# The state's addition in a decay recurrence: from VectorE to an identity product on TensorE

**Profile.** The page is one execution under the profiler, slowest core; times in us unless marked ns, Lnnn a source line. Parts: engine busy times, 40 slices in busy tenths (PEclk is TensorE's granted clock), DMA queues, the critical chain, the costliest instruction groups (busy, mean ns, idle before and its releaser), DMA issues.

```text
span 1973.8 us, 44313 instructions
## 1 busy us (share of the span) xinstructions
PE 1702.0 (86%) x17970; PEld 952.2 (48%) x17970; DVE 857.7 (43%) x1514; ACT 647.6 (33%) x1158; POOL 269.5 (14%) x330
## 2 busy tenths in 40 slices
PE   5998895987787777897988789999998897799996
PEld 2444543544443444444665664354445655653452
DVE  1567524111111111276866763151357848642331
ACT  3314611000000000135544635252246536433442
POOL 0002211111111111004331200000002303000001
PEclk8998996999999999999999899999999998999998
DMA  9759015999999999701000003110211000012101
GB/s 358 268 192 303 1 43 213 365 422 423 426 424 425 423 424 423 305 33 49 31 3 2 3 5 126 43 43 33 81 43 35 4 2 2 4 66 105 43 1 43
DMA packets 75100, 307.77 MB, mean 156 GB/s; under 512 B 10908, under 2 KB 22300, under 8 KB 57888
## 3 DMA queue, kind: packets, MB, share of 16 engines
q1 hardware_dynamic: 63280, 291.98, 37.6%
q0 software_dynamic: 5360, 9.33, 1.3%
q10 hardware_dynamic: 6272, 3.81, 0.6%
HBM read 301.01 MB, written 16.52 MB: 161 GB/s over the span
## 4 chain that ended last, share of the span: by engine, by line
PE 73%; DVE 12%; another core or an unknown queue 6%; ACT 4%; issue 3%; ACTq 1%; DMA 1%; DVEq 0%; POOL 0%; POOLq 0%
PE bank L509 13%; PE bank L2368 12%; PE bank L2384 6%; PE bank L1079 6%; PE bank L568 4%; PE bank L2206 3%; PE bank L2290 3%; PE bank L1050 2%; PE bank L561 2%; PE bank L525 2%; ACT arena L1091 1%; PE bank L2230 1%; PE bank L2218 1%; PE bank L549 1%
## 5 line engine op out<-in xcount | busy, mean ns | idle before, releaser
L509 PE MATMUL bank<-hT,arena 128*128 128x512 f32 (+1 forms) x640 | 286.9, 604 | 3.8 <-ACTq L1092 2.4
L2368 PE MATMUL bank<-arena 128*64 128x256 f32 x1792 | 214.9, 397 | 68.2 <-remote 68.2
L2368 PEld LDWEIGHTS bank<-arena 128*64 128x64 f32 x1792 | 134.4, 142 | 159.0 <-issue 108.5
L509 PEld LDWEIGHTS bank<-hT,arena 128*128 128x128 f32 (+1 forms) x640 | 122.5, 193 | 161.1 <-issue 156.5
L2974 DVE COPY arena<-bank 128x256 f32<-128x256 f32 x32 | 13.6, 424 | 329.4 <-PE bank L2376 329.4
L568 PE MATMUL bank<-hT,arena 128*128 128x512 f32 x224 | 121.7, 657 | 8.5 <-ACTq L1092 6.8
L2384 PE MATMUL bank<-arena 128*64 128x512 f32 x448 | 104.0, 606 | 16.4 <-remote 16.4
L2628 ACT ACTIVATE arena<-bank 128x512 f32<-128x512 f32 x32 | 19.1, 597 | 294.8 <-PE bank L2384 294.8
L1091 ACT ACTIVATE arena<-bank 128x512 f32<-128x512 f32 (+2 forms) x124 | 73.2, 590 | 117.7 <-PE bank L509 79.4
L1079 PE MATMUL bank<-arena 128*128 128x512 f32 x256 | 110.4, 593 | 0.0
L549 PE MATMUL bank<-arena 64*64 64x64 f32 x3200 | 73.1, 233 | 24.8 <-DVE arena L1841 10.3
(11 more groups left out here) (459 smaller groups left out, 2966.6 us busy)
## 6 DMA issues: line engine op xcount, KB each, us to landing
arena<-w_gate SPq DMA_DIRECT2D x28, 2048.0 KB, 30.4
arena<-w_up SPq DMA_DIRECT2D x28, 2048.0 KB, 21.0
arena<-w_down SPq DMA_DIRECT2D x28, 2048.0 KB, 26.3
arena<-w_ada SPq DMA_DIRECT2D x12, 2048.0 KB, 20.0
arena<-w_in SPq DMA_DIRECT2D x10, 2048.0 KB, 9.4
arena<-w_out SPq DMA_DIRECT2D x6, 2048.0 KB, 7.8
arena<-w_in SPq DMA_DIRECT2D x6, 1536.0 KB, 6.5
hT<-w_up SPq DMA_DIRECT2D x4, 2048.0 KB, 20.9
```

The source lines that it names most:

```text
L509: m = pe.matmul(bank[b][0:w, :], slot2(n)[:, k, c:c + w], hT[:, k, :], start=(k == 0), stop=(k == KD - 1))
L2368: mm = pe.matmul(bank[b][c * CAP:(c + 1) * CAP, 0:FE // 2], XT[j][:, k % 4, k // 4, :], e_slot(e_at(e, i), KD)[:, k, c * (FE // 2):(c + 1) ...
```

**Timings so far.**

| | before |
|---|---|
| median of 3 executions | 1974.73 us (1974.01 to 1977.77) |
| profiled execution, its own time | 1975.6 us |
| its span in the trace | 1973.8 us |
| TensorE (products) busy | 1702.0 us, 86% |
| VectorE busy | 857.7 us, 43% |
| ScalarE busy | 647.6 us, 33% |
| mean granted TensorE clock | 0.954 |

**Reference program.**

```python
def step(s, inp):
    r_t, w_t, k_t, v_t, kk_t, b_t = inp
    sa = jnp.einsum('nhij,nhj->nhi', s, -kk_t)
    s = s * w_t[:, :, None, :] + sa[..., None] * b_t[:, :, None, :] + v_t[..., None] * k_t[:, :, None, :]
    y = jnp.einsum('nhij,nhj->nhi', s, r_t)
    return s, y
...
_, y = lax.scan(step, s0, xs)
y = bidir_merge(jnp.moveaxis(y, 0, 1))
```

**Modification.** In steps 1 to 6, TensorE opens the increment's bank with the product of an identity matrix and the last state, 128 x 128 x 128, and both of a direction's pairs of keys' products follow on it, ahead of the wait for u. Before, the keys' products of the second pair (`i == 1`) stood between u's products. VectorE then only multiplies the bank by `ge`. Step 0 stays as it was.

```diff
-                def keys_values(d, t, f, i):
+                def keys_values(d, t, f, i, start=True):
                     for s in range(2):
                         pe.matmul(bank[4 + d][half(s), i * GD:(i + 1) * GD], r_kmtok[half(f), d, t, 2 * i + s, :],
-                                  r_vtok[half(f), t, (2 * i + s) * GD:(2 * i + s + 1) * GD], start=True, stop=False)
+                                  r_vtok[half(f), t, (2 * i + s) * GD:(2 * i + s + 1) * GD], start=start, stop=False)
...
                         for d in range(2):
                             t, f = divmod(chunk_at(d, n), 2)
-                            keys_values(d, t, f, 0)
+                            if n == 0:
+                                keys_values(d, t, f, 0)
+                            else:
+                                pe.matmul(bank[4 + d][:, 0:2 * GD], ident, r_S[:, d, n - 1].rearrange("p i g -> p (i g)"),
+                                          start=True, stop=False)
+                                for i in range(2):
+                                    keys_values(d, t, f, i, start=False)
...
                             for i in range(2):
-                                if i == 1:
+                                if n == 0 and i == 1:
                                     keys_values(d, t, f, 1)
                                 for s in range(2):
                                     m = pe.matmul(bank[4 + d][half(s), i * GD:(i + 1) * GD], r_btok[half(f), d, t, 2 * i + s, :],
-                                                  r_u0[d][half(f), t, 2 * i + s, :], start=False, stop=True)
+                                                  r_u0[d][half(f), t, 2 * i + s, :], start=False, stop=(n == 0 or i == 1))
                             m.then_inc(sem(f"g_inc_done{d}"), 1)
...
                             inc_done[d].wait()
-                            if n == 0:
-                                dve.tensor_tensor(S, inc, ge, ALU.mult).then_inc(sem(f"g_s_full{d}"), 1)
-                            else:
-                                chain(dve.tensor_tensor(S, r_S[:, d, n - 1], inc, ALU.add))
-                                dve.tensor_tensor(S, S, ge, ALU.mult).then_inc(sem(f"g_s_full{d}"), 1)
+                            dve.tensor_tensor(S, inc, ge, ALU.mult).then_inc(sem(f"g_s_full{d}"), 1)
```

**After the run.** The kernel needs nearly the same time, 0.38% more.

The changed kernel takes 1980.22 us (median of 22 executions, 1976.80 to 1987.57) where the kernel before takes 1974.01 us (22 executions), 6.2 us more by the medians. The measured ratio is 1.0038, 95% interval 1.0029 to 1.0048, so about 7.5 us slower. The forecast was 1972.9 us.

A forecast was written before the change was run, and what follows sets the result against it. VectorE was taken to bound the 2.26 us step; after the change, about 2.05 us of TensorE work plus short waits makes 2.1 us. Twelve times 0.15 us saves about 1.8 us: 1972.9 us, range 1969.0 to 1976.0 us.

The forecast's parts named there:

- the price of the crossings: In each recurrence step on TensorE, changing from quarter-size to full-size products was put at perhaps 0.1 us.
- VectorE as the bound: In a 2.26 us recurrence step VectorE sets the length, waiting only 0.16 us.
- two additions a step: In VectorE's recurrence step at most two additions can come off, about 0.6 us a step and 7 us in all.
- About 1.5 us of quarter-size work in a later step: TensorE's 76 products in a later recurrence step take about 1.5 us; the rest of 2.26 us is waiting.
- Two identity products at 0.45 us: TensorE's new identity products, two full-size passes of 0.11 us each per direction, add 0.45 us a step.
- The keys' products, which no longer hide ahead of u: Keys, 0.12 us per direction, now precede u's products; that slot becomes some 1.3 us, u ready after 0.95 us.
- The strongest way to the other side: Size changes drain TensorE's array on four crossings: step 2.45 us, kernel 1977 us; slower by over 0.2% had chance 0.07.

**Why the prediction was wrong.**

The main cause of the measured outcome is the size of the identity product, not its work: it is full-size (128 x 128) and stands in a stream of quarter-size (64 x 64) products, so TensorE has to cross between the sizes four times a step. One crossing in and one out cost about 0.4 us beyond the passes, 0.8 us a step. With both identity products side by side, which takes one pair of crossings out, the step fell from 2.91 us to 2.45 us on the mean, and the kernel was level with the one before (ratio 1.0001, 0.9982 to 1.0019). With the identity product cut into quarter-size ones, twice as many passes and no crossing, the steps without a pause of TensorE took 1.99 to 2.34 us.

The step of the prediction that failed is the price of the crossings: it set down "perhaps 0.1 us" a step for changing sizes, from no row, and the trace shows about 0.8 us.

Point by point:

- **VectorE as the bound, and two additions a step, about 0.6 us and 7 us in all, as the most that can come off.** The bound was read rightly: with TensorE relieved of six products a step and the addition kept, the step stayed at 2.26 us. The ceiling was far above what could be had. With the addition left out and nothing put in its place, the undisturbed steps took 2.00 to 2.11 us, 0.15 to 0.26 us less. With TensorE's pauses in the other steps the mean was 2.26 us and the kernel at 0.9983 (0.9963 to 1.0002). Behind VectorE stood the loop through both engines, in which each waits for the other in turn.
- **About 1.5 us of quarter-size work in a later step, the rest of 2.26 us as waiting.** This held. The 60 and 76 counted were passes (two for each product). In a step of the changed kernel, 2.91 us from the first state product to the next step's, the two identity products with their crossings take 1.24 us and one wait for the new state 0.24 us, which leaves 1.4 us for the 76 quarter-size passes, 0.02 us each.
- **Two identity products at 0.45 us, and changing sizes at perhaps 0.1 us.** This is the term that was mis-sized. The passes were priced rightly: the loads of one identity product stand 0.11 us apart. But in the trace after, its first weight load starts 0.20 us after the last quarter-size one (1173.62 to 1173.83), which among themselves follow every 0.025 us on the mean; and from there to the next quarter-size load are 0.42 us, of which its two passes of 0.11 us explain 0.22. That is 0.62 us for one identity product and 1.24 us for two, where 0.55 us was set down. The price of 0.11 us a pass came from a row of 64 full-size passes that follow each other, where no crossing shows. The Trainium skill, page "TensorEngine Tiling (Array Packing)", section "Key Properties", says that changing the tiling mode, not just the tile, drains TensorE; this trace agrees in that a gap stands at every change of size, about 0.2 us on the way in and 0.2 us on the way out.
- **The keys' products, which no longer hide ahead of u.** Right in kind: putting the second pair's keys back behind u shortened the step by 0.15 us, from 2.91 to 2.76 us. The slot from the state's first product to u's was 1.97 us (1173.25 to 1175.22), not 1.3 us. Both u were ready 1.36 us after the state's first product (not 0.95 us), 0.6 us before TensorE came to them.
- **The strongest way to the other side: a drain on each of four crossings, a step of 2.45 us, a kernel of 1977 us.** This was the mechanism that decided, and it was priced too low: a step 0.35 us above the forecast of 2.1 us, where the measured one is 0.8 us above it. What came, slower by over 0.2%, had been given a chance of 0.07. Twelve steps of 0.65 us more than before are 7.8 us; the recurrences grew by 7.5 us, and the profiled kernel by 7.6 us.

The 1.24 us of the identity products do not all come on top. Put into the kernel that lacks the addition, they lengthened the step by 0.65 to 0.76 us (from 2.00 to 2.11 us without pauses, to 2.76 us), because they stand in part where TensorE waited for VectorE. Without them TensorE's weight loads stood 0.31, 0.15 and 0.21 us apart at three places of a step of 2.00 us; with them one such place of 0.13 us is left beside the crossings.

**What to carry to other kernels.**

A product that is meant to relieve another engine should have the size of the products around it, or stand together with others of its own size: count the crossings between sizes before the passes, and price them from a place in the trace where the sizes do change. Before moving work off the engine that sets a step, ask what the step would be if that work were free, because the other engine and the waits between the two may stand right behind it; a run with the work left out answers that for the price of one kernel. Read such a run step by step, since here a mean of 2.26 us was made of steps between 2.00 and 2.89 us.

**What the runs showed of the hardware that was not expected.**

A crossing from quarter-size to full-size products and back costs TensorE about 0.2 us each way, as much as some ten quarter-size passes at 0.02 us.

In some runs TensorE paused in the recurrence's steps for 0.16 to 0.66 us with nothing in the profile that it waited for: with the addition left out three times in the 12 measured steps, with the identity in quarters several times in each layer, with both identity products side by side once, with fewer products not at all, and in the kernel before and the changed one not either. Counted from the start of the program, the pauses of a layer stand 256 of TensorE's instructions (products and weight loads) or a multiple of that apart, and at the same counts in the different runs: in the second layer of the run with quarters they end at 1722.39, 1726.14, 1729.89 and 1733.92 us, with 256 instructions from each to the next. The profile's instruction queue moves about 16 KB at a time (136 packets, 2.23 MB in that run). Whether it is the supply of instructions that makes the pauses was not tested, nor why other runs pass the same counts without one.
